# Last block of a hybrid decoder trunk reordered, and the weight chunks issued in other blocks

**Profile.** One profiled execution on the slowest core, in us unless ns is written; L12 is line 12 of the kernel. 1 busy time (PEld: TensorE's weight loads), 2 busy tenths in 40 slices (PEclk: granted clock), 3 DMA queues, 4 the chain that ended last, 5 costly groups with the idle time before them and its releaser, 6 DMA issues.

```text
span 1220.6 us, 28053 instructions; the slowest of 8 cores (1199.9 to 1220.6 us)
## 1 busy us (share of the span) xinstructions
PE 1111.8 (91%) x10996; PEld 857.8 (70%) x11032; DVE 707.1 (58%) x1041; ACT 475.7 (39%) x761; POOL 175.0 (14%) x334
## 2 busy tenths in 40 slices
PE   3599989999899987999889999999989998799994
PEld 2477777777667765777667777777767776577772
DVE  3377876765445453555466677677635555455544
ACT  2233343343334442445443434333334434245432
POOL 2022110112111110111211213011211111011110
PEclk9799999999899997999999999999989999899997
DMA  9968841228992555234799233212693444724221
GB/s 162 177 148 145 181 141 35 70 89 129 212 222 71 123 141 147 77 109 122 126 178 169 75 96 119 91 64 86 100 208 85 107 133 110 179 75 109 75 70 41
DMA packets 71298, 146.41 MB, mean 120 GB/s; under 512 B 7264, under 2 KB 40928, under 8 KB 71136
## 3 DMA queue, kind: packets, MB, share of 16 engines
q1 hardware_dynamic: 37600, 110.80, 31.5%
q0 software_dynamic: 33568, 33.82, 21.1%
HBM read 115.57 MB, written 40.50 MB: 128 GB/s over the span
## 4 chain that ended last, share of the span: by engine, by line
PE 72%; DMA 11%; DVE 5%; ACT 4%; issue 4%; POOL 2%; SPq 1%; ACTq 0%; DVEq 0%; POOLq 0%
PE U L311 46%; PE U L341 13%; PE U L396 5%; DMA BIG<-XEB 5%; DMA RING<-w_in 3%; PE U L321 3%; PE HT L355 2%; SPq L1146 1%; DMA y_p<-XT 1%; DVE U L704 1%; ACT HB L504 1%; DMA XT<-y_p 1%; ACT BIG L550 1%; DMA XT<-xp 1%; DVE XT L707 1%
## 5 line engine op out<-in xcount | busy, mean ns | idle before, releaser
L311 PE MATMUL U<-H,RING 128*128 128x256 bf16 (+1 forms) x6336 | 689.9, 270 | 17.1 <-DMA RING<-w_in 8.0
L311 PEld LDWEIGHTS U<-H,RING 128*128 128x128 bf16 x6336 | 594.5, 99 | 90.2 <-issue 20.5
L341 PE MATMUL U<-RING,YB 128*128 128x512 bf16 x1070 | 241.7, 384 | 10.8 <-DVE YB L732 10.0
L341 PEld LDWEIGHTS U<-RING,YB 128*128 128x128 bf16 x1088 | 107.3, 99 | 139.6 <-issue 18.8
L704 DVE SCALAR_TENSOR_TENSOR U<-U,SM,GPOST 128x1024 f32<-128x1024 f32 x68 | 87.8, 1291 | 59.7 <-POOL SM L1009 59.2
L492 ACT ACTIVATE H<-HT 128x1024 bf16<-128x1024 bf16 x68 | 69.7, 1026 | 90.4 <-PE HT L355 90.4
L694 DVE SCALAR_TENSOR_TENSOR HB<-XT,SM,GPRE 128x1024 bf16<-128x1024 f32 x68 | 84.5, 1282 | 28.3 <-POOL SM L998 28.3
L521 ACT ACTIVATE T<-U 128x1024 bf16<-128x1024 f32 x68 | 69.5, 1021 | 70.5 <-PE U L341 67.6
L995 POOL TENSOR_SCALAR SM<-SM 128x2 f32<-128x2 f32 (+1 forms) x36 | 8.8, 243 | 609.5 <-ACT HB L504 609.5
L396 PE MATMUL U<-BIG,WP 128*32 128x256 bf16 (+1 forms) x2304 | 70.9, 287 | 23.4 <-DMA BIG<-XEB 21.0
L707 DVE TENSOR_TENSOR XT<-XT,U 128x1024 f32<-128x1024 f32 x68 | 83.1, 1222 | 7.1
(11 more groups left out here) (88 smaller groups left out, 864.4 us busy)
## 6 DMA issues: line engine op xcount, KB each, us to landing
y_p<-XT SPq DMA_DIRECT2D x64, 512.0 KB, 3.6
RING<-w_in POOLq DMA_DIRECT2D x24, 1024.0 KB, 26.5
XT<-y_p SPq DMA_DIRECT2D x48, 512.0 KB, 5.0
BIG<-XEB SPq DMA_DIRECT2D x64, 287.0 KB, 5.2
XT<-xp SPq DMA_DIRECT2D x16, 512.0 KB, 5.4
RING<-w_out POOLq DMA_DIRECT2D x8, 1024.0 KB, 40.0
BIG<-XEB SPq DMA_DIRECT2D x8, 608.0 KB, 10.8
GPRE<-norm_pre SPq DMA_DIRECT2D x4, 512.0 KB, 7.4
```

What stands on the lines that cost most here:

```text
L311: ins = pe.matmul(u4(st, name)[:, g, :], lhsT=RING[:, slot(st, c), k, g * 128:(g + 1) * 128], rhs=H[:, st.si % 2, k, 0:st.n], start=(k == ...
L341: ins = pe.matmul(un(st, name)[:, hf * 512:(hf + 1) * 512], lhsT=YB[:, k, ti * 128:(ti + 1) * 128], rhs=RING[:, slot(st, 6 + hf), k, :], s ...
```

**Starting point.**

| | us |
|---|---|
| median of 3 runs | 1272.09 |
| the runs | 1210.25, 1272.09, 1381.07 |
| the profiled execution | 1221.6 |
| its span, slowest core (6) | 1220.6 |
| spans of cores 0 to 5 and 7 | 1199.9, 1206.9, 1204.4, 1209.9, 1207.8, 1209.7, 1220.2 |
| TensorE busy, core 6 | 1111.8 (91%) |
| VectorE busy | 707.1 (58%) |
| ScalarE busy | 475.7 (39%) |
| POOL busy | 175.0 (14%) |

**Reference program.**

```python
def even_layer(x, ...):                    # layers 0 and 2
    z = rms_norm(x, pre_g) @ w_in          # 1024 -> 6*512: zb, zc, zh, ga, p, gb
    ya = zb * conv3(zc * zh) * silu(ga)
    yb = scale * W_grp(mean_w(p) - p) * silu(gb)          # windows 2, 4, 8, 16
    return x + rms_norm(concat(ya, yb) @ w_out, post_g)

def odd_layer(x, ...):                     # layers 1 and 3
    z = rms_norm(x, pre_g) @ w_in          # 1024 -> 6*512: u, v, gc, za, zb, gd
    yc = u * (tril(W_s) @ layer_norm(v) + b) * silu(gc)   # chunks of 128 rows
    yd = silu(layer_norm(dwconv31(za * sigmoid(zb)))) * silu(gd)
    return x + rms_norm(concat(yc, yd) @ w_out, post_g)
```

**Patch.**

1. Step 35, the last one, gets an order of its own on TensorE: convolution, u, gd, mean and mixer come ahead of the output projection of the step before, whose second tile is cut by the broadcast of the layer norm. Its own products go to a tile that isn't YB (the free half of H). VectorE, ScalarE and POOL follow that order; `ln_scale`, `ln_silu` and `y_d` run by tiles of 128 rows, each with its own signal.
2. In even steps `ln_scale` of the step before moves ahead of the pool sums.
3. A layer's last block issues four chunks of weights instead of six, the block behind it none instead of two, steps 1 and 2 none; blocks 2, 5, 6 and 7 of layers 0, 1 and 2 issue one each.

```diff
+         "odd last": ("za", "zb", "gc", "v", "u", "conv", "gd", "mix", "O0", "O1"),
...
+    def y_in(st):
+        return YB if st.nx is not None else H[:, (st.si + 1) % 2, :, :]
...
+            if st.nx is None:
+                pe.wait_ge(*S.yd.at((st.si, ti)))
...
-            ins.then_inc(*S.pp.up((st.si, name)))
+                if hf == 1:
+                    ins.then_inc(*S.pp.up((st.si, name)))
+                else:
+                    ln_bcast(halfway)
...
+            if st.nx is None:
+                inproj(st, 4)
+                conv(st)
+                inproj(st, 5)
+                ln_mean(st)
+                spatial(st)
+                outproj(st.prev, 0)
+                ln_var(st)
+                outproj(st.prev, 1, halfway=st)
+            else:
+                outproj(st.prev, 0)
+                outproj(st.prev, 1)
...
-        ln_bcast(steps[-1])
         outproj(steps[-1], 0)
         outproj(steps[-1], 1)
...
+            elif st.prev is not None:
+                a.wait_ge(*S.mso.at((st.prev.si, st.prev.nt - 1)))
...
+        def ln_silu_half(st, ti):
+            YN = yn4(st)[:, :, ti * 128:(ti + 1) * 128]
+            a.wait_ge(*S.yn.at((st.si, ti)))
+            for g in range(4):
+                ins = a.activation(out=YN[:, g, :], in_=YN[:, g, :], func=AF.Silu, scale=CLG[:, st.i, g:g + 1],
+                                   bias=CLB[:, st.i, g:g + 1])
+            ins.then_inc(*S.yn1.up((st.si, ti)))
...
+            if st.nx is None:
+                bias_d(st)
                 gd_silu(st)
+                ln_square(st)
+                ln_dev(st)
+                post_square(st.prev, 0)
+                for ti in range(2):
+                    ln_silu_half(st, ti)
+                post_square(st.prev, 1)
...
-        ln_silu(steps[-1])
         post_square(steps[-1], 0)
         post_square(steps[-1], 1)
...
+        def ln_scale_half(st, ti):
+            half = slice(ti * 128, (ti + 1) * 128)
+            YN = yn4(st)[:, :, half]
+            v.wait_ge(*S.lnb.at(st.si))
+            v.wait_ge(*S.ysq.at(st.si))
+            v.tensor_tensor(out=YN, in0=YN, in1=ML[:, half].unsqueeze(1).broadcast_to([128, 4, 128]), op=ALU.mult).then_inc(
+                *S.yn.up((st.si, ti)))
+
+        def y_d_half(st, ti):
+            half = slice(ti * 128, (ti + 1) * 128)
+            v.wait_ge(*S.yn1.at((st.si, ti)))
+            v.wait_ge(*S.sgd.at(st.si))
+            y_free(st)
+            v.tensor_tensor(out=y_in(st)[:, 4:8, half], in0=yn4(st)[:, :, half], in1=sgd4(st)[:, :, half], op=ALU.mult).then_inc(
+                *S.yd.up((st.si, ti)))
...
                 v.wait_ge(*S.px_in.at(st.si))
+            ln_scale(st.prev)
             v.wait_ge(*S.px.at(st.si))
...
-            ln_scale(st.prev)
             y_d(st.prev)
...
-            v.tensor_tensor(out=YB[:, 0:4, 0:st.n], in0=g4(st, T0), in1=G, op=ALU.mult).then_inc(*S.ym.up(st.si))
+            v.tensor_tensor(out=y_in(st)[:, 0:4, 0:st.n], in0=g4(st, T0), in1=G, op=ALU.mult).then_inc(*S.ym.up(st.si))
+            if st.nx is None:
+                for ti in range(2):
+                    ln_scale_half(st, ti)
+                for ti in range(2):
+                    y_d_half(st, ti)
+                    post_rows(st.prev, ti)
...
-        ln_scale(steps[-1])
-        y_d(steps[-1])
         post_rows(steps[-1], 0)
         post_rows(steps[-1], 1)
...
-            n0 = st.chunk0 + NSLOT
-            if st.begins and st.l:
-                n0 = st.chunk0 - 8 + NSLOT
...
             if st.ends:
                 for c in range(4):
-                    load_chunk(n0 + c)
+                    load_chunk(st.chunk0 + NSLOT + c)
             if st.par == 1:
                 v_scale(st)
             post(st.prev, 0)
+            if st.nx is None:
+                ln_pow(st)
             post(st.prev, 1)
-            if st.si in (1, 2):
-                load_chunk(6 + 2 * st.si)
-                load_chunk(7 + 2 * st.si)
-            if st.begins and st.l:
-                load_chunk(n0 + 6)
-                load_chunk(n0 + 7)
-            if st.ends:
-                load_chunk(n0 + 4)
-            if st.par == 1 and st.kind == "p":
+            if st.b in (2, 5, 6, 7):
+                load_chunk(st.chunk0 + 8 + (2, 5, 6, 7).index(st.b))
+            if st.par == 1 and st.kind == "p" and st.nx is not None:
                 ln_pow(st)
-            if st.ends:
-                load_chunk(n0 + 5)
```

More of the change, by code:

```diff
@@ L99, in unit_table @@
     for st in steps:
-        for name in PESEQ["even" if st.par == 0 else "odd" if st.kind == "p" else "odd samples"]:
+        for name in PESEQ["even" if st.par == 0 else "odd samples" if st.kind == "s" else "odd" if st.nx is not None else "odd last"]:
             if name[0] != "O":
@@ L429, in ln_bcast, with spatial @@
             ins.then_inc(*S.lnb.up(st.si))
+        def spatial(st):
+            unit_free(st, "mix")
+            pe.wait_ge(*(S.nt if st.kind == "p" else S.vn_a).at(st.si))
+            if st.begins:
+                pe.wait_ge(*S.wmb.at("all"))
+            wm = WMT if st.kind == "p" else WMTS
+            VN = DVN[:, 0:1024].rearrange("p (t c) -> p t c", t=2)
+            for g in range(4):
+                for ti in range(st.nt):
+                    ins = pe.matmul(u4(st, "mix")[:, g, ti * 128:(ti + 1) * 128], lhsT=VN[:, ti, g * 128:(g + 1) * 128],
+                                    rhs=wm[:, st.i, g, :], start=True, stop=True)
+            ins.then_inc(*S.pp.up((st.si, "mix")))
         def odd(st):
@@ L459, in odd @@
                 h_turn(st.nx, 1)
-            unit_free(st, "mix")
-            pe.wait_ge(*(S.nt if st.kind == "p" else S.vn_a).at(st.si))
-            if st.begins:
-                pe.wait_ge(*S.wmb.at("all"))
-            wm = WMT if st.kind == "p" else WMTS
-            VN = DVN[:, 0:1024].rearrange("p (t c) -> p t c", t=2)
-            for g in range(4):
-                for ti in range(st.nt):
-                    ins = pe.matmul(u4(st, "mix")[:, g, ti * 128:(ti + 1) * 128], lhsT=VN[:, ti, g * 128:(g + 1) * 128],
-                                    rhs=wm[:, st.i, g, :], start=True, stop=True)
-            ins.then_inc(*S.pp.up((st.si, "mix")))
+            if st.nx is not None:
+                spatial(st)
         def row_sums(i):
@@ L531, in h_evac, with bias_d @@
             copy(H[:, st.si % 2, :, ti * 128:(ti + 1) * 128], HT[:, :, :]).then_inc(*S.hev.up((st.si, ti)))
+        def bias_d(st):
+            YN = yn4(st)
+            a.wait_ge(*S.pp.at((st.si, "conv")))
+            if st.prev.par == 1:
+                a.wait_ge(*S.yd.at(st.prev.si))
+            elif st.l == 1:
+                a.wait_ge(*S.bias.at("all"))
+            for g in range(4):
+                ins = a.activation(out=YN[:, g, :], in_=u4(st, "conv")[:, g, :], func=AF.Identity, bias=CDB[:, st.i, g:g + 1])
+            ins.then_inc(*S.yn0.up(st.si))
         def ln_square(st):
             a.wait_ge(*S.yc.at(st.si))
-            a.wait_ge(*S.mso.at((st.prev.si, st.prev.nt - 1)))
+            old = st.prev if st.nx is not None else st.prev.prev
+            a.wait_ge(*S.mso.at((old.si, old.nt - 1)))
             a.activation(out=g4(st, YSQ), in_=yn4(st), func=AF.Square).then_inc(*S.ysq.up(st.si))
@@ L652, in odd @@
                 copy(DVN[:, 0:512], VS).then_inc(*S.vn_a.up(st.si))
-            post_square(st.prev, 0)
-            post_square(st.prev, 1)
-            if st.kind == "s":
+            if st.nx is None:
+                bias_d(st)
                 gd_silu(st)
-            a.wait_ge(*S.pp.at((st.si, "conv")))
-            if st.prev.par == 1:
-                a.wait_ge(*S.yd.at(st.prev.si))
-            elif st.l == 1:
-                a.wait_ge(*S.bias.at("all"))
-            for g in range(4):
-                ins = a.activation(out=YN[:, g, :], in_=u4(st, "conv")[:, g, :], func=AF.Identity, bias=CDB[:, i, g:g + 1])
-            ins.then_inc(*S.yn0.up(st.si))
-            h_evac(st.nx, 0)
-            h_evac(st.nx, 1)
-            if st.kind == "p":
                 ln_square(st)
-                gd_silu(st)
                 ln_dev(st)
+                post_square(st.prev, 0)
+                for ti in range(2):
+                    ln_silu_half(st, ti)
+                post_square(st.prev, 1)
+            else:
+                post_square(st.prev, 0)
+                post_square(st.prev, 1)
+                if st.kind == "s":
+                    gd_silu(st)
+                bias_d(st)
+                h_evac(st.nx, 0)
+                h_evac(st.nx, 1)
+                if st.kind == "p":
+                    ln_square(st)
+                    gd_silu(st)
+                    ln_dev(st)
         pre_square(steps[0])
@@ L707, in post_rows, with bf_copy @@
             v.tensor_tensor(out=x, in0=x, in1=o, op=ALU.add).then_inc(*S.xn.up((st.si, ti)))
+        def bf_copy(st):
+            v.wait_ge(*S.yn0.at(st.si))
```

(1 more changed line is left out.)

39 lines of the change are left out of this document (23 added, 16 removed).

**Predicted.** The prediction took matmuls to bound the kernel, TensorE holding 72% of the last-ending chain. 1221.6 - 5.5 - 3.5 - 4.65 - 0 - 5.8 = 1202.2 us (forecast 1196 to 1208, chance 0.51); whole range 1187 to 1260.

**Effect.** The edit saved 0.7% of the run time.

The changed kernel has a median of 1202.95 us over six runs (1198.07 to 1325.45); six runs of the kernel before have 1212.5 (1209.73 to 1381.07). The slow runs of either kernel, with one die at a lower clock, are left out of the ratio: it is 0.993, with an interval of 0.9909 to 0.9951. The change is a gain of 0.7%, some 8.5 us, and not the 19.4 us of the forecast, although the forecast time of 1202 us was met. The two fit together because the profiled execution of before, 1221.6 us, on which the sum stood, lies 8 to 12 us above the four lowest of the six runs of that kernel (1209.7, 1210.3, 1211.4, 1213.6; the other two are 1272.1 and 1381.1). The error in the base and the error in the gain cancelled, and that was luck.

A forecast was written before the change was run, and what follows sets the result against it.

The forecast's parts named there:

- B: Layer 1 to layer 2, measured from layer 1's last convolution to layer 2's block 5; forecast gains 3.5 and 4.65 us.
- C: Layer 2 to 3, measured from layer 2's block 5 to layer 3's third convolution; nothing removed, 0 us, up to 5.4 either way.
- A: Layer 0 to 1, block 5 to third convolution: chunk loads moved away from the boundary save 5.5 us, up to 9.4.
- the stall ahead of the first convolution: At a layer's start, layers 1 and 3: stays unchanged, still 4.23 us on core 6 with four chunks.
- B, product first: Block 0 of layer 2: scaling ahead of the pool sums removes TensorE's wait for YB; 3.5 us, bound 2.9.
- B, the late x tile: Layer 2, some 30 us later: without the second chunk pair, a 2.99 us stall and slow matmuls go; 4.65 us, or 0.
- E: Twelve single chunk issues on POOL's queue, transfers beside x stores and loads: 0 us, else 4.65 us per place.
- waits of ScalarE that were to be a sign against it: ScalarE waiting for x tiles in blocks 3 and 6 to 8 would make the prediction wrong.
- the loads don't matter: Rival, chance 0.17: the four chunks that stay make the stalls by themselves; 9.3 us left, to 1212.
- D: Last block: the new order ends TensorE earlier, with an added wait ahead of the broadcast; 5.8 us, bounds 4.5 and 6.6.
- Pairs out of step: Rival, chance 0.25: core 6 gets core 0's cheaper layer boundaries; 30.3 us gained, to 1191.
- Slower: Rival, chance 0.07: single chunks in blocks 2, 5, 6, 7 delay x loads, twelve places by 4.65 us, to 1258.

The follow-up runs named there:

- the repeat of before: The kernel before, unchanged, profiled a second time on another chip; ratio 0.9985 (0.9963 to 1.0007).
- the loads alone: The kernel before with only the chunk loads moved, to singles in blocks 2, 5, 6 and 7; ratio 0.998 (0.996 to 0.9999).
- the power first: The changed kernel with POOL's layer norm power ahead of the output norm in the last block; ratio to the kernel before 0.992 (0.9893 to 0.9946).
- its repeat: The changed kernel, unchanged, run and profiled again on another chip; ratio to the kernel before 0.9916 (0.9885 to 0.9947).

**Why the prediction was right in its time and wrong in its gain.**

**The base: the step that failed first.** The sum began at 1221.6 us and costed its terms on core 6, "because core 6 sets the time". It set the time of that execution. Cores 6 and 7 had 5 us each in B and in C that the other six had not, and in the repeat of before core 6 has the one in B and not the one in C. The forecast weighed this execution only against the median of 1272 and called it quick; the lowest run shown, 1210, already stood 11 us under it. With 1211 as base and the terms as forecast, the time would have been some 1192.

**A, forecast 5.5 (up to 9.4).** Profile to profile 5.8 in the mean. Over all kernels it is 195.5 - 192.5 = 3.0 with the change's own places. What was expected there did go: second to third convolution of layer 1 has 37.2 us before, and 34.0 after, on all cores. The forecast said that the stall ahead of the first convolution would be unchanged. It is not, and this is the step that failed. In layer 1 its mean is 2.2 to 3.2 us with the loads in their old places and 4.5 to 5.1 in three of the four kernels with a chunk in block 7 (1.7 in the profiled execution). In layer 3 it went from 1.8 to 2.3 in the profiled execution, and to 3.8, 4.5 and 4.6 in the other three; core 6 and core 2, with 0.58 and 4.27 us where the earlier trace rows have 4.23, show that one core can't tell. The forecast also read A off the same work two layers on, and that is not quite the same: layer 1 has the idle time of the last section, 1.6 us in the mean before and 1.0 to 2.3 in the kernels of the table with the loads moved, and layer 3 has it nowhere.

**B, product first, forecast 3.5, bound 2.9.** Measured 3.3 in the mean of the cores and 3.4 on core 6. The mechanism was right. Set 4.73 us later, so that the broadcasts fall together, core 6 of after ends the pool sums at 628.95 (forecast 629.0) and the product at 630.24 (630.2), and makes the rows for the next block from 637.21 on (637.2). Only the wait that takes the old one's place is 1.20 us where 0.7 was forecast, and the transposes start at 638.76 for 638.6.

**B, the late x tile, forecast 4.65, other end 0.** The cause was right: the stall goes with the moved loads and returns without them (3.83 us in the row above). The size was that of cores 6 and 7. In the mean of the cores the step from one output projection to the next took 30.7 us there before and 29.2 after, 1.5 us; the loads' share of B over all kernels is 1.2 to 1.4 us.

**C, forecast 0.** Failed as a step: 0.8 us worse in the profiled execution, 2.9 us over all kernels with a chunk in block 7. The forecast's reason, that nothing is removed, was true, and it overlooked what is added: the chunk in block 7 goes out some 23 us ahead of the four of the boundary, which then land later (last section).

**E, where the chunks go, forecast 0.** Right for blocks 2, 5 and 6: the stretch ahead of A, with block 2 of layer 0 in it, has 194.7 us for 195.6 in the mean, that between A and B, with blocks 5 and 6 of layer 1, has 205.6 for 206.7, and the kernels with blocks 1, 2, 5 and 6 have the shortest A of all. Wrong for block 7. The forecast looked for the price beside the chunk. There the transfers do slow down: in layer 2 the first x load beside block 7's chunk lands 9.5 to 10.7 us after its issue, mean of the cores, where it takes 4.4 to 5.1 without one. The lead of almost a block hides that, as forecast; of the waits of ScalarE that were to be a sign against it, in blocks 3 and 6 to 8, after has only 1.0 us on core 3 and 0.5 on core 6. The price comes at the boundary behind. Loads in the old places against the new ones are -3.0 (A), -1.3 (B) and +2.9 (C), 1.4 us, and the ratio of the loads alone says 0.2%, 2.4 us. Its rival "the loads don't matter" had the size nearly right (9.3 us left, measured 8.5), and the reason wrong: they matter by 4.3 us, and 2.9 are taken back.

**D, forecast 5.8, bounds 4.5 and 6.6.** Measured 3.2 in the mean, outside the bounds. On core 4 TensorE ends 33.3 us behind the last `v` projection where 30.1 was forecast. Three terms make up the 2.6 us that are missing. The broadcast starts 20.0 us behind the last `v` projection where 19.5 was forecast (the waits ahead of the convolution and the broadcast are 0.65 and 2.31 us for 0.3 and 2.0). From the broadcast to the last outputs it is 4.5 us where 3.5 was forecast: the chain over VectorE and ScalarE was taken too short, among it a tile's four SiLU calls at 1.3 us for 1.59, so that TensorE stands 2.06 us on six of the cores where 1.2 was forecast. And the last outputs take 1.7 us more than at full speed where 0.5 to 1.1 was allowed. That last term is the largest miss, 1.1 us, and with the power first it is gone on six of eight cores. The tail behind TensorE is 5.2 us, as forecast.

**The rivals.** "Pairs out of step" gave 1191 and did not come: A and C together did not fall by 16 us on any reading. Whether two cores of a pair meet at a boundary can't be read, as each core's times count from its own start; so the forecast's "the trace agrees in direction" had no row for it. Taken by neighbouring numbers, which no row shows to be the pairs, after has a cheap and a dear core in each: C is 186.5 and 188.9, 190.8 and 186.2, 190.9 and 186.9, 185.8 and 189.4. The Trainium skill, "HBM Reference", Specifications, says that the two cores of a memory domain share its bandwidth; no run here shows whether that makes the two prices of a boundary. "Slower" would have needed the price of 4.65 us at five places; single chunks have it at none of blocks 2, 5 and 6.

**The sum as measured**, in means over all kernels: -3.0 (A), -3.3 and -1.3 (B), +2.9 (C), -3.2 (D), together -7.9 us, where the ratio says some 8.5. In the single pair of profiles the mean span fell by 15.5 us and the slowest core's by 23.6: in C, A and the slowest core, this pair drew well.

**What to carry to other kernels.**

Cost an edit by the mean of all cores' stretches and the base by the lowest runs shown; the slowest core of one execution carries a draw of its own, here 10 us above the mean of the eight. When a transfer is moved, look also at the next crowded place behind its new one: a load that hides where it is can make the transfers that follow it late. Measure an edit between two marks that stand right around it, since a longer stretch takes in other idle times. And where an idle time is let into dense matmuls, ask whether another is close behind, and give the queue ahead of it to the operation that TensorE waits for.

**What the runs showed of the hardware.**

**Two idle times close together are dearer than one.** With the power first, TensorE has one wait of 2.06 us ahead of the last outputs, and in each of the two profiles with that order six of eight cores run them at full speed (7.07 us), two take about 8.75. Seven profiles have the other order, with a wait of 2.31 us that ends some 2.4 to 3.5 us before this one begins. There 51 of 56 cores have slow matmuls behind one of the two waits or both: all eight of after, seven in its repeat, and fewest, five, with the loads in blocks 1, 2, 5 and 6. How often the second of two waits brings them is shown; how the chip decides it is not. The Trainium skill, "TensorE: Matmul & The Clock Gate", What's actually happening, has TensorE at 1.2 GHz when idle and released to 2.4 by activity. By that rule, the mean clocks of 0.66 and 0.79 are parts at either level; the trace agrees, with 3.00 us for 8 matmuls against 1.89.

**A chunk of weights is felt by transfers that are issued after it has landed, on its own queue and on another.** In the four kernels of the group with a chunk in block 7, that chunk of layer 2 has landed 4.4 to 9.9 us before the boundary's first goes out, on all 32 cores. Still the boundary's first chunk then takes longer from issue to landing: 16.0 to 19.4 us in the mean of the cores, where the eight kernels without a chunk in block 7 of that layer have 11.1 to 12.5. The x tiles and the shifted rows of SyncE's queue come 1 to 3 us later with it. The four chunks of the boundary on core 4, issue to landing, in after and with the loads in blocks 1, 2, 5 and 6:

```profile
DMA to landing us min/median/max: 16.3/33.2/42.3
```

```profile
DMA to landing us min/median/max: 11.2/26.5/36.7
```

At the change from layer 1 to layer 2 it is otherwise. There the chunk of block 7 goes out 25 us ahead and has landed 7.9 to 11.4 us before, and the first chunk takes 11.5 to 13.1 us in every kernel, with and without it. Which resource carries the delay over is open; no run took it apart.

**Idle time that waits for nothing.** In layer 1's first block TensorE stands 3.40 us "issue" between two transposes (the row at 321.41 above), with their data ready. It is there with the loads moved and not moved, on single cores from nothing to 4.0 us. At the same place in layer 3 no profile has it, and in layer 1 no core has it where the boundary issues two chunks less. Its cause stays open.
